# Down projection of a decoder layer: 21 blocks with seven products instead of 14, six stage buffers, and half of the plain blocks' low parts by an accumulating DMA

**Profiler page.** The page is one execution under the profiler, slowest core; times in us unless marked ns, Lnnn a source line. Parts: engine busy times, 40 slices in busy tenths (PEclk is TensorE's granted clock), DMA queues, the critical chain, the costliest instruction groups (busy, mean ns, idle before and its releaser), DMA issues.

```text
span 1442.9 us, 19907 instructions
## 1 busy us (share of the span) xinstructions
PE 1430.9 (99%) x6610; PEld 1193.1 (83%) x6610; DVE 1199.0 (83%) x1909; ACT 733.6 (51%) x923; POOL 89.2 (6%) x97
## 2 busy tenths in 40 slices
PE   9999999999999999999999999999999999999997
PEld 9888888888778888888888888888888788888886
DVE  6867678965688988888988889988889888888887
ACT  7455544554565444444444444444445565666563
POOL 0711010720000000000000000000000000000000
PEclk9999999999999999999999999999999999999999
DMA  7755655555566666666666666666664656655653
GB/s 263 219 189 149 200 178 190 170 166 176 174 207 196 196 190 191 196 194 190 193 196 191 190 192 198 191 191 191 199 190 163 217 204 200 214 191 193 201 201 128
DMA packets 133283, 276.46 MB, mean 192 GB/s; under 512 B 9040, under 2 KB 22640, under 8 KB 132976
## 3 DMA queue, kind: packets, MB, share of 16 engines
q1 hardware_dynamic: 132416, 274.71, 60.9%
q10 hardware_dynamic: 816, 1.09, 0.2%
HBM read 273.67 MB, written 2.10 MB: 191 GB/s over the span
## 4 chain that ended last, share of the span: by engine, by line
PE 94%; DVE 3%; DMA 1%; issue 0%; ACT 0%; SPq 0%; POOL 0%; DVEq 0%; ACTq 0%
PE psum L1664 22%; PE psum L1668 22%; PE psum L1666 22%; PE psum L1892 16%; PE psum L1631 3%; PE psum L1873 2%; PE psum L1875 2%; PE psum L1874 2%; PE psum L1635 2%; DMA stage<-in_w_qkv 1%; DVE w_lo L1423 1%; PE psum L1712 0%; DVE up_T L1137 0%; PE psum L1718 0%; PE psum L1649 0%
## 5 line engine op out<-in xcount | busy, mean ns | idle before, releaser
L546 ACT CAST w_hi<-stage 128x1024 fp32r<-128x1024 f32 x381 | 400.7, 1053 | 532.8 <-PE psum L1668 495.8
L965 DVE TENSOR_TENSOR w_lo<-stage,w_hi 128x1024 fp32r<-128x1024 f32 x381 | 469.3, 1234 | 149.6 <-ACT w_hi L546 138.0
L1664 PE MATMUL psum<-w_hi,hT 128*128 128x512 f32 x1272 | 498.3, 392 | 0.0
L1668 PE MATMUL psum<-w_hi,hT 128*128 128x512 f32 x1272 | 495.3, 389 | 0.0
L1666 PE MATMUL psum<-w_lo,hT 128*128 128x512 f32 x1272 | 495.1, 389 | 0.0
L1668 PEld LDWEIGHTS psum<-w_hi,hT 128*128 128x128 f32 x1272 | 238.7, 188 | 49.9
L1664 PEld LDWEIGHTS psum<-w_hi,hT 128*128 128x128 f32 x1272 | 238.8, 188 | 49.5 <-DVE hT L994 0.3
L1666 PEld LDWEIGHTS psum<-w_lo,hT 128*128 128x128 f32 x1272 | 238.9, 188 | 49.1
L1892 PE MATMUL psum<-w_hi,hT 128*128 128x512 f32 x768 | 207.9, 389 | 0.1
L804 ACT CAST w_hi<-stage 128x1024 fp32r<-128x1024 f32 (+1 forms) x128 | 127.1, 1004 | 101.0 <-DMA stage<-in_w_down 57.2
L1423 DVE TENSOR_TENSOR w_lo<-stage,w_hi 128x1024 fp32r<-128x1024 f32 (+1 forms) x128 | 146.9, 1161 | 27.7 <-ACT w_hi L804 27.2
(11 more groups left out here) (195 smaller groups left out, 1262.3 us busy)
## 6 DMA issues: line engine op xcount, KB each, us to landing
stage<-in_w_gate SPq DMA_DIRECT2D x128, 512.0 KB, 3.6
stage<-in_w_up SPq DMA_DIRECT2D x128, 512.0 KB, 3.6
stage<-in_w_down SPq DMA_DIRECT2D x128, 512.0 KB, 4.7
stage<-in_w_qkv SPq DMA_DIRECT2D x93, 512.0 KB, 3.7
stage<-in_w_o SPq DMA_DIRECT2D x32, 512.0 KB, 3.7
stage<-in_w_qkv SPq DMA_DIRECT2D x6, 256.0 KB, 5.1
resid<-in_x SPq DMA_DIRECT2D x3, 512.0 KB, 8.9
post_g<-in_attn_post_g SPq DMA_DIRECT2D x1, 1024.0 KB, 5.6
```

The lines of the kernel that those rows point to most:

```text
L546: nc.scalar.copy(w_hi[s][:, :], stage[s][:, :]).then_inc(s_hi, 1)
L965: nc.vector.tensor_tensor(w_lo[s][:, :], stage[s][:, :], w_hi[s][:, :].bitcast(F32), ALU.subtract).then_inc(s_lo, 1)
L1664: nc.tensor.matmul(o, lo[:, k, ts], w_hi[s][:, w], start=(k == 0), stop=False, skip_group_check=True)
L1668: ins = nc.tensor.matmul(o, hi[:, k, ts], w_hi[s][:, w], start=False, stop=last and kk == 1, skip_group_check=True)
```

**Timings so far.**

- three runs: 1443.94, 1444.24, 1444.34 us; median 1444.24 us
- profiled execution: 1444.67 us, of which the span of the profile is 1442.9 us
- PE busy: 1430.9 us, 99% of the span
- DVE busy: 1199.0 us, 83%
- ACT busy: 733.6 us, 51%
- POOL busy: 89.2 us, 6%
- granted TensorE clock: 0.999

**Task.**

```python
def conv_glu_ffn(h, w_gate, w_up, conv_w, conv_b, w_down):
    ...
    return (jax.nn.gelu(g, approximate=True) * u) @ w_down   # (256 x 8192) @ (8192 x 2048)
...
x = x + rms_norm(y, ffn_post_g[l])
```

**Change tried.**

- `SUMMED` now names 21 blocks, 11 in pass 0 and 10 in pass 1, with one or two plain blocks between them.
- The low part of the second unit (j = 1) of each plain block from `g = 6` to `g = 61` is no longer made by DVE. After the cast to `w_hi`, ACT writes the negative high part into `w_lo`, and then a DMA issued by POOL adds the stage buffer to it, from SBUF to SBUF (`accum_op=ALU.add`), each such DMA 128 x 1024 float32, 512 KB. PE, and the load that will reuse the stage buffer, wait for this DMA (`s_dma_lo`). There are 36 of them.
- The stage buffers in Down are six instead of four; the two new ones lie in `hT`, where the entries of the activations become six instead of eight.

The core of the diff:

```diff
-SUMMED = ((5, 9, 13, 17, 21, 25, 29), (4, 8, 12, 16, 20, 24, 27))
+SUMMED = ((5, 7, 10, 12, 15, 17, 20, 22, 25, 27, 29), (4, 6, 9, 11, 14, 16, 19, 21, 24, 26))
+DMA_LOW_FROM = 6
 SLOTS = 6
-A_SLOTS = 8
+STAGES = 6
+A_SLOTS = 6
+WIDE_STAGE_FROM = 3
...
+        def low_by_dma(g, j):
+
+            p, q = blocks[g]
+            return j == 1 and q not in SUMMED[p] and DMA_LOW_FROM <= g < FINAL
...
+        def wait_low(eng, v):
+
+            if v in dma_lows_of:
+                eng.wait_ge(s_dma_lo[slot_of[v]], 16 * dma_lows_of[v])
+            else:
+                eng.wait_ge(s_lo, lows_of[v])
...
@@ SP: the loads of w_down
-                    sp.wait_ge(s_lo, unit_taken(u - RING))
+                    if stage_before[u] is None:
+                        sp.wait_ge(s_used, D_START)
+                    else:
+                        wait_taken(sp, stage_before[u])
...
@@ ACT: unit_high
-                slot_high(first_slot[g] + j, stage[u % RING][:, 0:width], width)
+                slot_high(first_slot[g] + j, unit_stage(u)[:, 0:width], width)
+                if low_by_dma(g, j):
+                    nc.scalar.activation(w_lo[slot_of[first_slot[g] + j]][:, :], unit_stage(u), ACT.Copy,
+                                         scale=-1.0).then_inc(s_minus_hi, 1)
...
@@ POOL, behind its last work of the attention part
+            for g in range(len(blocks)):
+                for j in range(2):
+                    v = first_slot[g] + j
+                    if low_by_dma(g, j):
+                        pool.wait_ge(s_minus_hi, minus_his_of[v])
+                        nc.gpsimd.dma_start(w_lo[slot_of[v]][:, :], unit_stage(2 * g + j),
+                                            accum_op=ALU.add).then_inc(s_dma_lo[slot_of[v]], 16)
...
@@ DVE
                     for j in range(2):
-                        unit_low(g, j)
+                        if not low_by_dma(g, j):
+                            unit_low(g, j)
...
@@ PE: plain_block (and likewise in summed_block)
-                    pe.wait_ge(s_lo, slot_used(v))
+                    wait_low(pe, v)
```

More of the change, by code:

```diff
@@ L117, in layer_kernel @@
         resid = sb("resid", [P, TT, D])
+        hT_at = (nc.sbuf_base + 31) // 32 * 32
         hT = sb("hT", [P, KT, 2, SEQ], F32R)
@@ L121, in layer_kernel @@
         stage = [stage_all[:, s * UNIT:(s + 1) * UNIT] for s in range(RING)]
+        stage_wide = nc.alloc_sbuf_tensor_at("stage_wide", [P, (STAGES - RING) * UNIT], F32,
+                                             offset=hT_at + 2 * A_SLOTS * 2 * SEQ * 4)
+        stage += [stage_wide[:, s * UNIT:(s + 1) * UNIT] for s in range(STAGES - RING)]
         w_hi = [sb(f"w_hi{s}", [P, UNIT], F32R) for s in range(RING)]
@@ L264, in layer_kernel @@
         s_ffn_g = sem("ffn_gain_rows_loaded")
-        s_stage = [sem(f"stage_full{s}") for s in range(RING)]
+        s_stage = [sem(f"stage_full{s}") for s in range(STAGES)]
         s_hi = sem("w_hi_ready")
@@ L327, in layer_kernel @@
         s_w_sum = sem("weight_sums_ready")
+        s_minus_hi = sem("minus_w_hi_ready")
+        s_dma_lo = [sem(f"w_lo_accumulated{s}") for s in range(SLOTS)]
         s_p1 = sem("first_product_copied")
@@ L413, in block_used, with wait_taken, unit_stage, quarters @@
             return slot_used(last_slot[g])
-        def unit_taken(u):
-            return D_START + u + 1 if u < 0 else D_START + first_slot[u // 2] + u % 2 + 1
+        def wait_taken(eng, u):
+            if u < 0:
+                eng.wait_ge(s_lo, D_START + u + 1)
+            else:
+                wait_low(eng, first_slot[u // 2] + u % 2)
+        def low_by_dma(g, j):
+            p, q = blocks[g]
+            return j == 1 and q not in SUMMED[p] and DMA_LOW_FROM <= g < FINAL
+        lows_of, dma_lows_of, minus_his_of = [], {}, {}
+        lows, dma_lows = D_START, [0] * SLOTS
+        for g in range(len(blocks)):
+            for j in range(last_slot[g] + 1 - first_slot[g]):
+                v = first_slot[g] + j
+                if low_by_dma(g, j):
+                    dma_lows[slot_of[v]] += 1
+                    dma_lows_of[v] = dma_lows[slot_of[v]]
+                    minus_his_of[v] = len(minus_his_of) + 1
+                else:
+                    lows += 1
+                lows_of.append(lows)
+        def wait_low(eng, v):
+            if v in dma_lows_of:
+                eng.wait_ge(s_dma_lo[slot_of[v]], 16 * dma_lows_of[v])
+            else:
+                eng.wait_ge(s_lo, lows_of[v])
+        stage_of, stage_before, loads_of = [], [], []
+        stages_in_turn = [(s, s - RING) for s in range(RING)]
+        loads = [D_START // RING] * RING + [0] * (STAGES - RING)
+        for u in range(2 * len(blocks)):
+            if u == 2 * WIDE_STAGE_FROM:
+                stages_in_turn = [(s, None) for s in range(RING, STAGES)] + stages_in_turn
+            s, before = stages_in_turn.pop(0)
+            loads[s] += 1
+            stage_of.append(s)
+            stage_before.append(before)
+            loads_of.append(loads[s])
+            stages_in_turn.append((s, u))
+        def unit_stage(u):
+            return stage[stage_of[u]]
+        def quarters(g):
+            s = stage_of[2 * g]
+            pair = (stage_all[:, s * UNIT:(s + 2) * UNIT] if s < RING
+                    else stage_wide[:, (s - RING) * UNIT:(s - RING + 2) * UNIT])
+            return pair.rearrange("p (b n) -> p b n", b=4)
         def sums_before(g):
@@ L521, in _ @@
                     u = 2 * g + j
-                    sp.wait_ge(s_lo, unit_taken(u - RING))
-                    sp.dma_start(stage[u % RING][:, :], down_rows[:, 2 * q + j, p * UNIT:(p + 1) * UNIT]
-                                 ).then_inc(s_stage[u % RING], 16)
+                    if stage_before[u] is None:
+                        sp.wait_ge(s_used, D_START)
+                    else:
+                        wait_taken(sp, stage_before[u])
+                    sp.dma_start(unit_stage(u), down_rows[:, 2 * q + j, p * UNIT:(p + 1) * UNIT]
+                                 ).then_inc(s_stage[stage_of[u]], 16)
             for t in range(TT):
@@ L1426, in unit_low @@
             def unit_low(g, j, width=UNIT):
-                slot_low(first_slot[g] + j, stage[(2 * g + j) % RING][:, 0:width], width)
+                slot_low(first_slot[g] + j, unit_stage(2 * g + j)[:, 0:width], width)
             def sums(g):
@@ L1442, in sums @@
                 if before:
-                    dve.wait_ge(s_lo, block_used(before[-1]))
+                    dve.wait_ge(s_lo, lows_of[last_slot[before[-1]]])
                     dve.wait_ge(s_a_lo, entry[before[-1]] + 2)
@@ L1905, in summed_block @@
                 pe.wait_ge(s_a_lo, e + 1)
-                pe.wait_ge(s_lo, slot_used(v))
+                wait_low(pe, v)
                 rows_product(p_bank(p, 0), e, d, left, 0, t0, start).then_inc(s_used, 1)
-                pe.wait_ge(s_lo, slot_used(v + 1))
+                wait_low(pe, v + 1)
                 rows_product(c_bank(p, 0, 0), e, c, left, 1, t0, False)
@@ L1911, in summed_block @@
                 rows_product(c_bank(p, 0, 1), e + 1, c, right, 1, t1, False).then_inc(s_used, 1)
-                pe.wait_ge(s_lo, slot_used(v + 2))
+                wait_low(pe, v + 2)
                 rows_product(p_bank(p, 1), e + 1, a, left, 0, t0, start)
                 rows_product(p_bank(p, 3), e + 1, a, right, 1, t0, start).then_inc(s_used, 1)
-                pe.wait_ge(s_lo, slot_used(v + 3))
+                wait_low(pe, v + 3)
                 rows_product(p_bank(p, 2), e + 1, b, left, 0, t1, start)
```

8 lines of the change are left out of this document (4 added, 4 removed).

**Predicted.** PE was taken as the bound, busy 1430.9 of 1442.9 us. From 1444.67 us, -4.76 for fewer matmuls and +26.7 for late accumulates gave 1466.6, forecast as 1466 us; range 1438.5 to 1510 us.

**Effect.** The kernel now needs 1.2% more time.

The changed kernel takes 1461.76 us (median of 4 runs, 1461.55 to 1464.24), the kernel before 1444.29 us beside it: a ratio of 1.0122, 95% interval 1.011 to 1.0134. It is 17.5 us slower; 1466 had been forecast.

A forecast was written before the change was run, and what follows sets the result against it.

The forecast's parts named there:

- The saving: Down stage, PE: seven more blocks drop three matmuls each, 21 x 0.2267 = -4.76 us, if PE is always served.
- 99%: DVE over five blocks with all low parts: 25.5 of PE's 25.85 us; 85% with the second low part gone.
- The step that decides: Plain block behind a seven-product block: PE may wait for the second unit's accumulate, once behind each of 21 blocks.
- cover: Time from ACT's signal to PE's go before PE must wait: 7.48 - 2.25 = 5.23 us.
- The size of the DMA term: DMA 6.3 us plus 0.2 for handovers, 6.5 us; late by 1.27 us, 21 times: +26.7 us; this forecast had 56%.
- A fixed latency: The accumulate's time taken as one number, 6.3 us, between transfers of 5.6 and 7.0 us.
- For the second of two neighbouring plain blocks the slot comes free some 5 us earlier, so it is no issue: Second of two plain blocks in Down: PE was not to wait for its accumulate.
- The engine share: DMA engines in Down: ten loads 61%, three accumulates add 18 to 37%, making 79 to 98%; not the bound.
- The rival by a page: DMA in time, under 5.32 us; page estimates 3.2 us; PE never waits, 1439.5 us; chance 27%.
- The six stage buffers: Loads in Down get one more block of lead, some 5 us; effect on time put at nothing.

The follow-up runs named there:

- with them held back: The kernel with 15 DMAs, plus one SP wait holding the load two blocks on, and all behind it, until the accumulate landed: 1444.91 us, ratio 1.0001.
- 15 DMAs: Changed kernel, but only plain blocks behind another plain block take their second low part by DMA, the 21 others from DVE: 1453.34 us, ratio 1.0065.
- seven slots: Changed kernel with seven slots of weights instead of six, and four entries of hT instead of six, all 36 DMAs kept: 1472.08 us, ratio 1.0191.

**Why the prediction was right, and where it was off.**

- **The saving.** 21 matmuls fewer; with PE served, the change is worth 3.7 us (1441.03 against 1444.71 in its rounds) of the 4.76 worked out. The rest is waits for DVE (1.4 us against 0.7) and, at 99% of PE's pace, no more than that.
- **The step that decides** was right: ACT's cast 0.25 us behind PE, the negative high part ready at 2.25 us (chain above: cast start to signal 2.02 us, 2.00 forecast), cover 5.23 us, waits behind the blocks with seven products (13 of the 21 in the list, 0.3 to 3.7 us, where 1.3 us at each was forecast) and none at the second of two plain blocks in the changed kernel.
- **The size of the DMA term.** From ACT's signal to PE's go: 0.29 + 5.5 + 0.05 = 5.8 us at the median, where 6.5 was chosen. For the 21 DMAs in question the landings run from 4.6 to 7.8 us; those above 5.23 - 0.34 = 4.89 us, 16 of them, sum up to 16.3 us of lateness where 26.7 was forecast. What went the other way and had not been forecast: a restart of PE takes 0.1 us more than a running pair of matmuls (730 against 620 ns), and the first DMA had a cover of 4.0 us, not 5.23, so that PE stopped for 1.2 us more there, with the clock's fall behind it (1.6 us). 16.3 + 1.2 + 1.6 + some 1.5 for restarts = 20.6 us of the 21.8 that must be there (17.0 in span, 4.76 saved). That 6.3 us was chosen within a microsecond of the 5.5 measured is in part luck: it is the middle of two loads from HBM, and other kernels here show the same DMA at 4.7 and at 8.5 us.
- **A fixed latency** was the hidden error. The prediction treated the DMA's time as one number, with its spread as ignorance. The kernels with 15 DMAs and with seven slots show that it is set for the most part by the loads issued about it: 4.7 us with them held back, 8.5 with three about it. The late start of the first one and the single lagging engine of three others stay unexplained. The prediction's "For the second of two neighbouring plain blocks the slot comes free some 5 us earlier, so it is no issue" held in the changed kernel only since SP's own waits spaced the loads, and the 5 us by which the slot comes free earlier gave 3 us of cover in the kernel with 15 DMAs (8.2 against 5.23); where the loads came freely, these were the DMAs that made PE wait.
- **The engine share** was forecast at 79 to 98% and was 83 to 91% in windows of 26 us from 1150 us on. Choosing twice a load for an accumulate was right: 2.8 us of engine time against 1.3 (512 KB at 410 GB/s). ACT was forecast at 21.4 of 25.85 us, 83%, and was at 64 to 75%: its casts of 1.05 us start 0.95 apart.
- **The rival by a page.** The Trainium skill, "DMA: Bandwidth & Descriptors", section "Anatomy of one DMA", with 2.0 us + bytes / 436 GB/s, would have put this DMA at 3.2 us, an estimate, and the kernel at 1439.5. This case's traces agree only for the fastest plain copies (2.9 us); the median plain copy took 3.8 to 4.2 us beside loads, the accumulate alone on the engines 4.6. The Trainium skill, "Collectives: The Full Stack", section "The bandwidth ceiling: the fold count and why AG ≠ RS ≠ AR", says of a reduction between cores that its two source reads halve the rate of a copy. The halving agrees with the traces here, 197 against 410 GB/s for loads and 2.8 against 1.5 us of engine time for the plain copy; that it is the second read which does it, and not the adding, no run shows.
- **The six stage buffers** were put at nothing. That holds for 14 blocks (1445.2) and for no gain of their own, but 21 blocks on DVE without them take 1457.0 us and with them 1441.0. The prediction's "99%" for DVE left out that DVE with four buffers also waits for loads.

**What to carry to other kernels.**

Before work is moved off an engine, ask whether that engine makes anyone wait: here DVE at 99% did not, once it had six stage buffers, and the 20.7 us paid for its relief bought nothing. A DMA that produces an operand must be priced with what stands ahead of it in the engines, not by its median elsewhere, and held against the shortest slot-to-use distance, not the mean one. Where such a DMA must be, hold loads back around it: one wait on SP brought it from 8.5 to 4.7 us.

**What the runs showed of the hardware.**

- An accumulating DMA of 128 x 1024 float32 from SBUF to SBUF, issued by POOL: POOL busy 0.87 us, first packet 1.4 us after the issue as a rule and 3.2 us for the first one of the kernel, 2.8 us of all 16 engines, landing 4.6 us after the issue when alone. As a plain copy: POOL busy 0.54 us, 1.5 us of the engines, landing after 3.8 to 4.2 us.
- With three loads issued from 2.5 us before it to 0.4 behind, its first packets came 3.8 us after its issue, and it landed after 9.1 us.
- In three late accumulates one of the 16 engines worked on alone for some 1.5 us at the end (share 0.06).
- A stop of PE for 3.7 us was followed by half the granted clock (1.2 GHz) for 3.4 us; the stops of 0.3 to 2.7 us in the same kernel were not. The length of one stop doesn't decide it: in the kernel with seven slots a stop of 2.2 us was followed by a fall, and in the one with DMAs from block 8 on a stop of 3.3 us was not. PE's start behind the first stop, and the clock of the 5 us window:

```profile
1270.52 0.80 PE L1971 MATMUL psum<-w_hi,hT 128*128 128x512 f32 x1 [2.24 <-DMA w_lo<-stage_wide]
1270.00:1275.00 5.00, 4.48 (x13) 3.62 (x14) 3.99 (x6) 1.01 (x2) 0.24 (x1) 0.66 1.06 212
...
1310.50 0.73 PE L1968 MATMUL psum<-w_hi,hT 128*128 128x512 f32 x2 [3.32 <-DMA w_lo<-stage]
```
